# Feed-forward chunks of 8, 8, 8, 8, 8, 4 in place of 4, 8, 8, 8, 8, 8, and pool pieces two units later

## The chip, the cores and the metric

The kernel runs on the 8 cores of one Trainium2 chip, one launch, every core on its own tokens with no traffic between cores. The metric is the device time of the slowest core in microseconds (us), the median of several runs.

## What is computed

x has 4 sequences of 2048 tokens with 2048 channels. One layer: RMS norm; one combined input projection whose columns are three parts of a short gated convolution mixer (1024 wide), the values of a pooling mixer (1024 wide, trailing windows of 2, 4, 8, 16 tokens) and two gates; the mixers' outputs are gated, added, and projected back onto the residual. Then

```
h2 = rmsnorm(x, norm2_g)
x  = x + (silu(h2 @ w_gate) * (h2 @ w_up)) @ w_down     # 2048 -> 5632 -> 2048
return rmsnorm(x, final_g)
```

The change concerns the order in which the 5632 feed-forward channels (44 blocks of 128, `NF`) are computed and summed, the last RMS norm by its place behind them, and the start of the first half by its pool pieces.

## The kernel before

Each core has 1024 tokens, kept as two token halves of 512, with channels on the partitions: x is 16 channel blocks (`NB`) of 128 x 512 for each half. Work is cut into units, numbered by `unit_plan` (line 37): 16 units of the input projection (`cv`, `vb`, `b`), 16 gate units, 8 units of the output projection (`wo`), then feed-forward units. A unit is 1 MB of bf16 weights, loaded by a DMA that GpSimd issues into one of three or four places (`load_weights`, line 1880), three units ahead.

Most units are done by a Strassen-Winograd scheme: the two column blocks, the two halves of the contraction and the two token halves make a 2 x 2 by 2 x 2 product, computed with 7 products in place of 8. A product is 8 matmuls of 128x512 (4 for a down group of a chunk of 8). The sums of weight blocks (`weight_sum`, line 965) and of activation blocks (`act_sum`, `merge_sum`, `first_norm_sum`) are made ahead on VectorE (DVE); copies from bank to bank that seed the partial sums are on ScalarE (ACT, lines 1604, 1624, 1639: `cp1`, `cp2`, `cp3`); `difference` (line 1118) and `fourth_block` (1136), `third_block`, `second_block` on DVE finish a group. `period` (line 659) is the order on TensorE (PE): products 1, 6, 2, 7 of one group between products 5, 4, 3 of the group before. Product 4 waits for `difference`, product 3 for `fourth_block`. DVE's side of a period is `group` (line 1222), whose gaps are filled by `spare_work` from a plan made in Python (`sum_plan`, line 218): per unit and gap, which weight sums, activation sums, convolution taps and pool pieces come there. `POOL_STEPS` says how many pool pieces stand in each of the five gaps of a unit. In pool halves 0 and 1 a piece is a shifted addition (line 1039) or the last step, which takes the mean minus the token itself (lines 1044 to 1050).

The feed-forward is done in chunks (`CHUNKS`): for each block f of a chunk a unit `ff` computes gate and up (56 matmuls), and then `dn` units multiply the chunk's activations with w_down and add all 16 channel blocks to the residual in place, group after group (28 matmuls for a chunk of 8; line 1105 on DVE and lines 1974 and 1980 on GpSimd, `POOL` in the profile, do the additions). The first unit of the next chunk stands ahead of a chunk's `dn` units. Of the first chunk the four units 40 to 43 are plain (64 matmuls each), because the norm's factor comes late. The chunk of four is the first one, and its down projection is plain too: 16 pairs of block products of 4 matmuls per token half, in a loop of its own in `tensor_program`, added by `down_plain` (line 1363).

The last chunk has no `dn` units. Its down projection is plain (`last_down`): 16 blocks of half 0, then 16 blocks of half 1, 8 matmuls each, each block into one PSUM bank with a rotation of six banks from the third block on. `last_residual` (DVE, line 1105) adds each block to the residual, `last_square` (ACT, line 1788) squares it, and `add_last_square` (GpSimd, line 1959) adds the squares one after another, `SF += square`, for blocks 1 to 14 of half 0 and 1 to 12 of half 1; the squares go through a ring of six buffers. The rest of the squares, and `SF`, are summed over the partitions by matmuls with ones (`final_sum`, line 565), which PE reaches after block 1 of half 1 (for half 0) and at its very end (for half 1). `final_factor` (ACT) makes the factor, `final_vector` (DVE, line 1376) and `final_gpsimd` (line 1987) the results, and SP writes them out. GpSimd's order is: all adds of half 0, then the adds of half 1 with the final products of half 0 two blocks behind.

The first part of `last_down` (6 of the 8 matmuls of blocks 0 to 4 of half 0) fills the places between the last products of the last `ff` unit; the second part waits for the last activations.

Of the kernel before, what the change touches and what calls it, by code (L numbers as in the profile page):

```python
# [19 lines left out]
NB = 16  # L20
# [3 lines left out]
CHUNKS = (4, 8, 8, 8, 8, 8)  # L24
# [8 lines left out]
def dn_groups(c):  # L33
    return 16 // CHUNKS[c]
# [21 lines left out]
def job_plan():  # L56
# [3 lines left out]
    return jobs + [(u, 4096) for u in UNITS[32:]]  # L60
# [11 lines left out]
def pack_weights(inputs):  # L72
# [18 lines left out]
    for key, n in JOBS:  # L91
# [22 lines left out]
        elif kind == "dl":  # L114
            rows = [(F0[key[1]] + f) * 128 for f in range(8)]
            blk = np.concatenate([w_down[r:r + 128, b * 128:(b + 1) * 128] for b in range(4 * key[2], 4 * key[2] + 4)
                                  for r in rows], axis=1)
        else:
            _, c, u = key
            ng, n2 = dn_groups(c), CHUNKS[c] // 2  # L120
# [14 lines left out]
            if n >= 4 and u[0] != "dl" and u[:2] != ("dn", 0) and not (u[0] == "ff" and u[1] == 0)]  # L135
N_FF0 = 40
N_DL = len(UNITS) - 4
# [18 lines left out]
def groups_of(n):  # L156
    u = UNITS[n]
    return range(dn_groups(u[1])) if u[0] == "dn" else range(1)
# [6 lines left out]
SEG_FIRST = [(4, 0), (N_FF0 + NPL, 0), (N_FF0 + NPL + 3, 0)]  # L165
# [47 lines left out]
POOL_STEPS = {4: (0, 1, 1, 1, 1), 7: (0, 0, 0, 0, 1), 8: (1, 0, 1, 0, 1), 9: (1, 0, 1, 0, 0),  # L213
# [4 lines left out]
def sum_plan():  # L218
# [3 lines left out]
    line, taps, slow = [("h", 3), ("w", 4, 2), ("h", 2), ("w", 4, 3)], [], [("pt", j, k) for j in range(2) for k in range(2)]  # L222
# [72 lines left out]
def build(counts):  # L295
# [13 lines left out]
    with ExitStack() as es:  # L309
# [30 lines left out]
        LD = signal("last_weights_landed", 16)  # L340
# [63 lines left out]
        def quadv(n):  # L404
            v = ba(RAW[wslot(n)], 4096).rearrange("p (q k c) -> p q k c", q=4, k=8)
            return {"11": v[:, 0], "12": v[:, 1], "21": v[:, 2], "22": v[:, 3]}

        def weight(n, name):
# [7 lines left out]
            return ba(SUM_AT[n, i], 1024).rearrange("p (k c) -> p k c", k=8)  # L416
# [44 lines left out]
        def last_dn(c):  # L461

            if c == 0:
                return "dp", NB - 1
            n = max(i for i, u in enumerate(UNITS) if u[:2] == ("dn", c))
            return "p", n, dn_groups(c) - 1, 3
# [176 lines left out]
        def first_bank_free(pe, n, g):  # L643
# [7 lines left out]
            elif n == N_FF0 + NPL + 3:  # L651
                pe.wait_ge(VD.h, VD.at("dp", 13))
            else:
                if n == N_FF0 + NPL + 4:
                    pe.wait_ge(VD.h, VD.at("dp", 14))
# [52 lines left out]
        def first_output_unit(pe):  # L708
# [45 lines left out]
        def tensor_program(pe):  # L754
# [85 lines left out]
            last_products(pe, 44, 0)  # L840

            for i in range(NB):
                if i == NB - 1:
                    product(pe, 47, 0, 1)
                u, t = divmod(i, 8)
                n = 45 + u
                gq, e = divmod(t, 2)
                B = (6, 3, 0)[i % 3]
                w = ba(RAW[wslot(n)], 4096).rearrange("p (e q g k d) -> p e q g k d", e=2, q=2, g=4, k=2)
                pe.wait_ge(LW[wslot(n)].h, LW[wslot(n)].at(n))  # L850
                if i == 0:
                    pe.wait_ge(VD.h, VD.at("act", 3, 0))
                elif i == 2:
                    pe.wait_ge(AD.h, AD.at("c12", 44, 0))
                elif i > 2:
                    pe.wait_ge(VD.h, VD.at("dp", i - 3))
# [11 lines left out]
            last_down(pe, 0, 1, rot[1], range(6))  # L868
            product(pe, N_DL - 1, 0, 4)
            pe.wait_ge(AD.h, AD.at("c12", N_DL - 2, 0))  # L870
            last_down(pe, 0, 2, rot[2], range(6))
            product(pe, N_DL - 1, 0, 3)
            for b in range(3, 5):
                last_down(pe, 0, b, rot[b], range(6))
# [32 lines left out]
        def last_down(pe, h, b, B, ks):  # L907
            u = b // 4
            n = N_DL + u
            if u < 3:  # L910
                pe.wait_ge(LW[wslot(n)].h, LW[wslot(n)].at(n))
            else:
                pe.wait_ge(LD.h, LD.at(n))
            w = ba(RAW[wslot(n)] if u < 3 else PCS[0], 4096).rearrange("p (b f d) -> p b f d", b=4, f=8)[:, b % 4]
            run(pe, bank(B), lambda k: w[:, k, :],
                lambda k: actv(slot_of(PAIR0[LAST_C] + k // 2), ("1" if k % 2 == 0 else "2") + str(h + 1)), ks, 0,
                7).then_inc(MM.h, MM.up("dl", h, b, ks[-1]))
# [78 lines left out]
        def act_sum(v, pair, i):  # L996
            name, a, c, op = BSPEC[i]
            sl = slot_of(pair)
            v.wait_ge(VD.h, VD.at("act", 2 * pair + (i > 0), 1))
            if i in (1, 2):  # L1000
# [216 lines left out]
        def block_of(n, g):  # L1217

            u = UNITS[n]
            return u[1] if u[0] == "wo" else u[2] * dn_groups(u[1]) + g  # L1220
# [142 lines left out]
        def down_plain(v, i):  # L1363

            b = 4 * (i // 8) + (i % 8) // 2 + 8 * (i % 2)
            B = (6, 3, 0)[i % 3]
            v.wait_ge(MM.h, MM.at("dp", i))
            x = x1v[:, :, b, :]
            v.tensor_tensor(out=x, in0=two(B), in1=x, op=ALU.add).then_inc(VD.h, VD.up("dp", i))

# [8 lines left out]
        def last_residual(v, h, b):  # L1379
            v.wait_ge(MM.h, MM.at("dl", h, b, 7))  # L1380
            add_residual(v, h, b, bank(last_banks()[h * NB + b]), ("dl", h, b))

        def vector_program(v):
# [62 lines left out]
            first_conv_taps(v, 1, 1)  # L1446
            first_bu(v, 1, (2, 3))
# [40 lines left out]
            last_blocks(v, 44, 0)  # L1488
            for i in range(NB):
                down_plain(v, i)  # L1490
                if i == 0:
                    act_sum(v, 2, 0)
                elif 8 <= i < 12:
                    weight_sum(v, 47, i - 8)
            for n, g in GROUPS:
                if n >= 47:
# [89 lines left out]
        def seed_second_bank(a, n, g):  # L1586
# [8 lines left out]
            elif n == N_FF0 + NPL + 3:  # L1595
                a.wait_ge(VD.h, VD.at("dp", 13))
# [5 lines left out]
            if n == N_FF0 + NPL + 4:  # L1602
                a.wait_ge(VD.h, VD.at("dp", 14))
            a.copy(out=bank(Y), in_=bank(X)).then_inc(AD.h, AD.up("cp1", n, g))  # L1604

        def seed_third_bank(a, n, g):
# [12 lines left out]
            elif n == N_FF0 + NPL + 3:  # L1619
# [5 lines left out]
            if was is not None and n not in (N_FF0 + NPL, N_FF0 + NPL + 3):  # L1625
# [48 lines left out]
        def behind_second(a, n, g):  # L1674
# [15 lines left out]
            elif kind == "ff":  # L1690
# [4 lines left out]
                elif n == N_FF0 + NPL:  # L1695
                    a.wait_ge(VD.h, VD.at("act", 2, 1))
                a.activation(out=tS[p], in_=bank(Y), func=AF.Silu).then_inc(AD.h, AD.up("c12", n, g))  # L1697
# [116 lines left out]
        def scalar_program(a):  # L1814
# [65 lines left out]
        def load_weights(g, n):  # L1880
# [241 lines left out]
```

## Time and profile before

| what | us |
|---|---|
| median of 3 runs | 1448.89 (1448.69 to 1449.14) |
| profiled execution | 1450.47 |
| its span (slowest core, 7) | 1448.9 |
| spans of the 8 cores | 1446.1 to 1448.9 |
| PE busy | 1419.8 (98%) |
| DVE busy | 824.1 (57%) |
| ACT busy | 415.7 (29%) |
| POOL busy | 284.3 (20%) |
| matmuls of line 531, 128x512 | 6368 |

The mean granted TensorE clock is 0.994 to 0.995 on all cores. "L531" is line 531 of the kernel, the helper in which every matmul but those with ones is issued; PE is TensorE, PEld its weight loads, POOL GpSimd. Granted clock 1.00 is the 2.4 GHz level, 0.50 the 1.2 GHz level.

### The profile page before, as it was taken

The numbers are of one execution on the slowest core, as the hardware profiler recorded it, in microseconds if no ns is written. First come the engines' busy times: TensorE is split into PE (matmuls) and PEld (weight loads), VectorE is DVE, ScalarE is ACT, GpSimd is POOL, SyncE is SP. The second block draws the span as 40 slices with busy tenths as digits, with TensorE's granted clock in tenths as the row PEclk, the third lists the DMA queues.
The fourth block names the chain that finished last, engine by engine and source line by source line (L and its number), as shares of the span: only waits on it lengthen the run. The fifth ranks groups of instructions, "written<-read, shape, count | busy, mean of one in ns | idle before, by whom it ended". The sixth has DMA issues, their size and how long they took to land.

```text
span 1448.9 us, 22127 instructions; the slowest of 8 cores (1446.1 to 1448.9 us)
## 1 busy us (share of the span) xinstructions
PE 1419.8 (98%) x6848; PEld 646.3 (45%) x6848; DVE 824.1 (57%) x1261; ACT 415.7 (29%) x717; POOL 284.3 (20%) x291
## 2 busy tenths in 40 slices
PE   8999999999999999999999999999999999999995
PEld 3444444444444444444444444444444444444442
DVE  4995676655455555466654655465546554654345
ACT  3512222222222234331122332233223322332143
POOL 1500000000000036530000430043004300330066
PEclk9999999999999999999999999999999999999997
DMA  9934425544454587525444454444444544444435
GB/s 235 172 64 88 82 50 101 94 81 77 84 98 87 111 200 156 95 44 103 74 87 88 82 93 88 88 81 95 88 87 81 95 86 88 83 92 88 84 73 211
DMA packets 27039, 143.18 MB, mean 99 GB/s; under 512 B 3120, under 2 KB 3376, under 8 KB 12592
## 3 DMA queue, kind: packets, MB, share of 16 engines
q0 software_dynamic: 18432, 116.40, 44.4%
q1 hardware_dynamic: 8496, 25.37, 5.3%
q8 instruction: 61, 1.00, 0.3%
q14 instruction: 50, 0.41, 0.1%
HBM read 249.77 MB, written 8.39 MB: 178 GB/s over the span
## 4 chain that ended last, share of the span: by engine, by line
PE 94%; DMA 2%; DVE 2%; issue 1%; ACT 0%; DVEq 0%; SPq 0%; ACTq 0%
PE ps L531 93%; DMA arena<-x_t 2%; PE ps L565 1%; DVE arena L1376 0%; DVE arena L1320 0%; DVE arena L932 0%; DVE arena L1269 0%; DVE arena L1044 0%; DVE arena L1276 0%; DVE arena L982 0%; ACT arena L1543 0%; DVE arena L1039 0%; DVE arena L1296 0%; DVEq L309 0%; SPq L479 0%
## 5 line engine op out<-in xcount | busy, mean ns | idle before, releaser
L531 PE MATMUL ps<-arena 128*128 128x512 bf16 x6368 | 1380.1, 379 | 9.6 <-DVE arena L1269 2.9
L531 PEld LDWEIGHTS ps<-arena 128*128 128x128 bf16 x6368 | 622.1, 98 | 764.6 <-issue 20.9
L982 DVE TENSOR_TENSOR arena<-arena 128x1024 bf16<-128x1024 bf16 x368 | 259.7, 707 | 5.6 <-DVE arena L982 0.5
L1898 POOL DMA_DIRECT2D arena<-wpack x103 | 55.6, 540 | 855.8 <-PE ps L531 736.1
L1624 ACT COPY ps<-ps 128x512 f32<-128x512 f32 x108 | 61.7, 571 | 317.2 <-PE ps L531 298.2
L1136 DVE TENSOR_TENSOR arena<-ps,arena 128x512 f32<-128x512 f32 x100 | 69.2, 692 | 132.4 <-PE ps L531 132.2
L1604 ACT COPY ps<-ps 128x512 f32<-128x512 f32 x108 | 61.7, 571 | 280.4 <-PE ps L531 243.8
L1105 DVE TENSOR_TENSOR arena<-ps,arena 128x512 f32<-128x512 f32 x128 | 87.8, 689 | 86.4 <-PE ps L531 83.6
L1182 DVE TENSOR_TENSOR arena<-arena 128x512 bf16<-128x512 f32 x40 | 27.7, 692 | 132.0 <-ACT arena L1697 132.0
L1118 DVE TENSOR_TENSOR arena<-ps,arena 128x512 f32<-128x512 f32 x108 | 74.3, 688 | 40.6 <-PE ps L531 36.9
L1639 ACT COPY arena<-ps 128x512 f32<-128x512 f32 x108 | 64.0, 593 | 0.0
L1974 POOL TENSOR_TENSOR arena<-arena 128x512 f32<-128x512 f32 x32 | 50.3, 1572 | 49.2 <-DVE arena L1136 49.2
L1078 DVE TENSOR_TENSOR arena<-ps,arena 128x512 f32<-128x512 f32 x32 | 22.1, 692 | 65.4 <-PE ps L531 65.4
L1980 POOL TENSOR_TENSOR arena<-arena 128x512 f32<-128x512 f32 x32 | 41.8, 1307 | 55.1 <-ACT arena L1724 55.1
L1089 DVE SCALAR_TENSOR_TENSOR arena<-ps,prm,arena 128x512 f32<-128x512 f32 x32 | 24.0, 750 | 31.8 <-ACT arena L1666 19.4
L1951 POOL TENSOR_TENSOR arena<-arena 128x512 f32<-128x512 f32 x29 | 38.0, 1310 | 13.9 <-ACT arena L1651 13.0
L1162 DVE TENSOR_TENSOR arena<-ps,arena 128x512 bf16<-128x512 f32 x40 | 27.7, 692 | 22.7 <-PE ps L531 22.7
L1722 ACT ACTIVATE arena<-ps 128x512 f32<-128x512 f32 x40 | 23.9, 597 | 46.0 <-PE ps L531 46.0
L1959 POOL TENSOR_TENSOR arena<-arena 128x512 f32<-128x512 f32 x26 | 33.1, 1271 | 15.3 <-ACT arena L1788 12.3
L1697 ACT ACTIVATE arena<-ps 128x512 f32<-128x512 f32 x40 | 23.9, 597 | 40.9 <-PE ps L531 40.9
L1666 ACT ACTIVATE arena<-ps,prm 128x512 f32<-128x512 f32 x16 | 11.0, 687 | 74.0 <-PE ps L531 74.0
L1724 ACT COPY arena<-ps 128x512 f32<-128x512 f32 x38 | 22.2, 584 | 25.2 <-PE ps L531 25.2
(102 smaller groups left out, 578.9 us busy)
## 6 DMA issues: line engine op xcount, KB each, us to landing
arena<-wpack POOLq DMA_DIRECT2D x104, 1024.0 KB, 8.8
arena<-x_t SPq DMA_DIRECT2D x8, 1024.0 KB, 14.4
arena<-x_t SPq DMA_DIRECT2D x16, 512.0 KB, 6.0
out<-arena SPq DMA_DIRECT2D x32, 256.0 KB, 2.8
arena<-wpack POOLq DMA_DIRECT2D x16, 320.0 KB, 4.0
arena<-wpack POOLq DMA_DIRECT2D x8, 256.0 KB, 17.5
arena<-x_t SPq DMA_DIRECT2D x1, 128.0 KB, 2.5
prm<-sparams SPq DMA_DIRECT2D x1, 64.0 KB, 3.0
```

What stands on the lines that cost most here:

```text
L531: ins = pe.matmul(out, lhs(k), rhs(k), start=(k == first), stop=(k == last), skip_group_check=True)
L982: v.tensor_tensor(out=weight(n, name), in0=weight(n, a), in1=weight(n, c), op=op).then_inc(VD.h, VD.up("w", n, i))
L1105: v.tensor_tensor(out=x, in0=src, in1=x, op=ALU.add).then_inc(VD.h, VD.up(*key))
L1118: v.tensor_tensor(out=tD[p], in0=bank(banks_of(n, g)[2]), in1=tD[p], op=ALU.subtract).then_inc(VD.h, VD.up("f", n, g))
L1136: v.tensor_tensor(out=out, in0=bank(Y), in1=tD[p], op=ALU.add).then_inc(VD.h, VD.up("g", n, g))
L1604: a.copy(out=bank(Y), in_=bank(X)).then_inc(AD.h, AD.up("cp1", n, g))
L1624: a.copy(out=bank(Z), in_=bank(Y)).then_inc(AD.h, AD.up("cp2", n, g))
L1639: a.copy(out=tD[p], in_=bank(Y)).then_inc(AD.h, AD.up("cp3", n, g))
L1898: g.dma_start(out=ba(RAW[wslot(n)], sz), in_=wpack[:, off:off + sz]).then_inc(LW[wslot(n)].h, LW[wslot(n)].up(n))
L1951: g.tensor_tensor(out=S2[:, h, :], in0=S2[:, h, :], in1=tE[TE["sq2", h, b]], op=ALU.add).then_inc(GD.h, GD.up("sq2", h, b))
L1974: g.tensor_tensor(out=x, in0=tD[PAR[n, i]], in1=x, op=ALU.add).then_inc(GD.h, GD.up("c22", n, i))
L1980: g.tensor_tensor(out=x, in0=tE[PAR[n, i]], in1=x, op=ALU.add).then_inc(GD.h, GD.up("c11", n, i))
```

## The change

`CHUNKS` becomes 8, 8, 8, 8, 8, 4. With it:

- Chunk 0 has eight blocks: units 40 to 43 stay plain, units 44 to 47 are Strassen units like the others, and its down projection is four `dn` units of two groups, in the usual scheme. The plain loop for it on PE and `down_plain` on DVE go away, with the break in the scheme behind unit 44. The activation sums of the first two pairs (8) are put into DVE's gaps of unit 44.
- The last chunk has four blocks (`KL` = 4): its plain down projection has 4 matmuls per block, 2 of them (`KL - 2`) in the first part, and two weight units (`NDL` = 2) of eight channel blocks each in place of four. The load that was issued last, into the places of weight sums, is gone.
- The pool pieces of pool halves 0 and 1 move from the gaps of unit 4 to units 5 and 6, and `first_norm_sum(2)` from a gap of unit 4 to a place ahead of `first_bu` of half 1.
- In `first_output_unit` the last slice of product 6 of unit 32 goes ahead of product 1 of unit 33.

```diff
-CHUNKS = (4, 8, 8, 8, 8, 8)
+CHUNKS = (8, 8, 8, 8, 8, 4)
+KL = CHUNKS[-1]
+NDL = KL // 2
+DLB = NB // NDL
...
-        units += [("dn" if c + 1 < NCH else "dl", c, u) for u in range(8 // dn_groups(c))]
+        units += [("dn", c, u) for u in range(4)] if c + 1 < NCH else [("dl", c, u) for u in range(NDL)]
...
-POOL_STEPS = {4: (0, 1, 1, 1, 1), 7: (0, 0, 0, 0, 1), 8: (1, 0, 1, 0, 1), 9: (1, 0, 1, 0, 0),
+POOL_STEPS = {5: (0, 0, 1, 1, 1), 6: (1, 0, 0, 0, 0), 7: (0, 0, 0, 0, 1), 8: (1, 0, 1, 0, 1), 9: (1, 0, 1, 0, 0),
...
-    line, taps, slow = [("h", 3), ("w", 4, 2), ("h", 2), ("w", 4, 3)], [], [("pt", j, k) for j in range(2) for k in range(2)]
+    line, taps, slow = [("h", 3), ("w", 4, 2), ("w", 4, 3)], [], [("pt", j, k) for j in range(2) for k in range(2)]
...
+        if n == N_FF0 + NPL:
+            line += [("a", p, i) for p in range(NPL // 2) for i in range(4)]
...
             product(pe, 32, 0, 2, range(7))
+            product(pe, 32, 0, 6, range(7, 8))
             product(pe, 33, 0, 1)
-            product(pe, 32, 0, 6, range(7, 8))
             product(pe, 32, 0, 2, range(7, 8))
...
             period(pe, 44, 0, early=True)
-            last_products(pe, 44, 0)
-
-            for i in range(NB):
...
-                for h in range(2):
-                    ins = run(pe, bank(B + h), lambda k: w[:, e, k % 2, gq, k // 2, :],
-                              lambda k: actv(slot_of(k // 2), "%d%d" % (k % 2 + 1, h + 1)), range(4), 0, 3)
-                ins.then_inc(MM.h, MM.up("dp", i))
-            for n in range(47, N_DL):
+            for n in range(45, N_DL):
                 for g in groups_of(n):
-                    period(pe, n, g, early=n == 47)
+                    period(pe, n, g)
 
             rot = last_banks()
-            last_down(pe, 0, 0, rot[0], range(6))
+            last_down(pe, 0, 0, rot[0], range(KL - 2))
             product(pe, N_DL - 1, 0, 5)
...
             for b in range(NB):
                 if b >= 5:
                     last_bank_free(pe, rot, b)
-                last_down(pe, 0, b, rot[b], range(6 if b < 5 else 0, 8))
+                last_down(pe, 0, b, rot[b], range(KL - 2 if b < 5 else 0, KL))
             pe.wait_ge(VD.h, VD.at("act", 43, 1))
             for b in range(NB):
                 last_bank_free(pe, rot, NB + b)
-                last_down(pe, 1, b, rot[NB + b], range(8))
+                last_down(pe, 1, b, rot[NB + b], range(KL))
                 if b == 1:
                     final_sum(pe, 0)
             final_sum(pe, 1)
...
             first_conv_taps(v, 1, 1)
+            first_norm_sum(v, 2)
             first_bu(v, 1, (2, 3))
...
             load_behind(g, N_DL - 1)
-            off, sz = JOFF[UNITS[N_DL + 3]]
-            g.wait_ge(MM.h, MM.at("p", N_DL - 1, 0, 3))
-            g.dma_start(out=ba(PCS[0], sz), in_=wpack[:, off:off + sz]).then_inc(LD.h, LD.up(N_DL + 3))
```

`add_last_square`, `last_square`, `final_sum`, `ONES_LAST` (which squares go to the ones matmuls) and the division of the final products between DVE and GpSimd are not changed. The rest of the diff changes waits to the new order.

## Rows read from the trace of the kernel before

**Rows 1.** The page: the chain that ended last by engine, and the costliest group.
```profile
PE 94%; DMA 2%; DVE 2%; issue 1%; ACT 0%; DVEq 0%; SPq 0%; ACTq 0%
...
L531 PE MATMUL ps<-arena 128*128 128x512 bf16 x6368 | 1380.1, 379 | 9.6 <-DVE arena L1269 2.9 <-DVE arena L1118 2.5 <-DMA arena<-wpack 2.5
```
**Rows 2.** Chain in order of time (start us, us, what), from the feed-forward on.
```profile
618.09 783.90 PE ps L531 x3632
1401.99 1.72 PE ps L565 x4
1403.71 24.17 PE ps L531 x112
1427.88 3.45 PE ps L565 x8
```
**Rows 3.** Timeline, PE (start, us; idle before and its releaser in brackets).
```profile
94.30 7.07 PE L531 MATMUL ps<-arena 128*128 128x512 bf16 x32 [0.18 <-DVE arena L932]
...
106.43 12.14 PE L531 MATMUL ps<-arena 128*128 128x512 bf16 x48 [2.53 <-DVE arena L1118]
...
518.66 7.71 PE L531 MATMUL ps<-arena 128*128 128x512 bf16 x35 [0.75 <-ACT ps L1624]
```
**Rows 4.** Windows: PE, PEld, DVE, ACT, POOL busy, PE clock, DMA share, GB/s.
```profile
103.90:106.40 2.50, 0.00 (x0) 0.00 (x1) 2.40 (x6) 0.00 (x0) 0.00 (x0) 0.98 0.00 0
106.40:109.80 3.40, 3.37 (x9) 1.22 (x10) 1.66 (x4) 0.00 (x0) 0.00 (x0) 0.51 0.00 0
109.80:113.00 3.20, 3.20 (x16) 1.44 (x15) 0.69 (x1) 1.07 (x2) 0.53 (x1) 1.00 0.11 10
```
**Rows 5.** Timeline, DVE: units 4 and 5, and unit 32.
```profile
97.08 2.36 DVE L932 TENSOR_TENSOR arena<-arena 128x2048 bf16<-128x2048 bf16 x2
...
102.15 1.23 DVE L1039 TENSOR_TENSOR arena<-arena 128x1039 f32<-128x1039 f32 x1
...
103.91 1.22 DVE L1044 SCALAR_TENSOR_TENSOR arena<-arena 128x1024 bf16<-128x1024 f32 x1
...
515.29 1.10 DVE L993 TENSOR_TENSOR arena<-arena 128x512 bf16<-128x512 bf16 x3 [0.17 <-DVE arena L1101]
```
**Rows 6.** Timeline, POOL, from the last down projection on.
```profile
1380.09 18.24 POOL L1959 TENSOR_TENSOR arena<-arena 128x512 f32<-128x512 f32 x13 [4.22 <-ACT arena L1788]
...
1398.59 1.27 POOL L1959 TENSOR_TENSOR arena<-arena 128x512 f32<-128x512 f32 x1 [0.26 <-ACT arena L1788]
1407.68 6.94 POOL L1959 TENSOR_TENSOR arena<-arena 128x512 f32<-128x512 f32 x5 [7.82 <-ACT arena L1788]
...
1422.52 4.10 POOL L1959 TENSOR_TENSOR arena<-arena 128x512 f32<-128x512 f32 x3
```
**Rows 7.** Timeline, DVE, at the start of half 1.
```profile
1407.11 0.75 DVE L1376 SCALAR_TENSOR_TENSOR arena<-arena,prm,ps 128x512 f32<-128x512 f32 x1 [0.88 <-ACT arena L1803]
...
1408.38 0.74 DVE L1376 SCALAR_TENSOR_TENSOR arena<-arena,prm,ps 128x512 f32<-128x512 f32 x1
```
**Rows 8.** Windows of the tail; the last row is of PE alone (busy, clock, DMA).
```profile
1380.00:1398.30 18.30, 18.30 (x86) 8.33 (x85) 7.92 (x12) 7.95 (x13) 16.49 (x13) 1.00 0.37 66
...
1407.70:1426.60 18.90, 18.90 (x89) 8.56 (x88) 13.17 (x21) 11.77 (x19) 17.61 (x14) 1.00 0.41 154
...
1434.00:1437.00 3.00, 0.00 (x0) 0.52 0.86 318
```
**Rows 9.** Durations: line 1959 (min/median/max ns), groups (busy us, mean ns), weight loads.
```profile
L1959 POOL TENSOR_TENSOR arena<-arena x26: 1266/1270/1280, 1380.1 to 1425.3; 128x512 f32<-128x512 f32 x26
...
L982 DVE TENSOR_TENSOR arena<-arena 128x1024 bf16<-128x1024 bf16 x368 | 259.7, 707 | 5.6 <-DVE arena L982 0.5
...
L1974 POOL TENSOR_TENSOR arena<-arena 128x512 f32<-128x512 f32 x32 | 50.3, 1572 | 49.2 <-DVE arena L1136 49.2
...
L1002 DVE TENSOR_TENSOR arena<-arena 128x512 bf16<-128x512 bf16 x64 | 25.8, 423 | 5.7 <-DVE arena L1182 2.8
...
arena<-wpack POOLq DMA_DIRECT2D x104, 1024.0 KB, 8.8
```

More of the change, by code:

```diff
@@ L59, in job_plan @@
         jobs += [(("gate", j), 4096), (("mix", j), 1280)]
-    return jobs + [(u, 4096) for u in UNITS[32:]]
+    return jobs + [(u, 512 * CHUNKS[u[1]] if u[0] == "dn" else 4096) for u in UNITS[32:]]
 JOBS = job_plan()
@@ L114, in pack_weights @@
         elif kind == "dl":
-            rows = [(F0[key[1]] + f) * 128 for f in range(8)]
-            blk = np.concatenate([w_down[r:r + 128, b * 128:(b + 1) * 128] for b in range(4 * key[2], 4 * key[2] + 4)
+            rows = [(F0[key[1]] + f) * 128 for f in range(KL)]
+            blk = np.concatenate([w_down[r:r + 128, b * 128:(b + 1) * 128] for b in range(DLB * key[2], DLB * key[2] + DLB)
                                   for r in rows], axis=1)
@@ L134 @@
 STRASSEN = [n for n, u in enumerate(UNITS)
-            if n >= 4 and u[0] != "dl" and u[:2] != ("dn", 0) and not (u[0] == "ff" and u[1] == 0)]
+            if n >= 4 and u[0] != "dl" and not (u[:2] == ("ff", 0) and u[2] < NPL)]
 N_FF0 = 40
-N_DL = len(UNITS) - 4
+N_DL = len(UNITS) - NDL
 LAST_C = NCH - 1
@@ L157, in groups_of @@
     u = UNITS[n]
-    return range(dn_groups(u[1])) if u[0] == "dn" else range(1)
+    return range(2) if u[0] == "dn" else range(1)
 GROUPS = [(n, g) for n in STRASSEN for g in groups_of(n)]
@@ L415, in weight @@
                 return q["21"]
[L416 removed]
+            k = 8 if UNITS[n][0] != "dn" else CHUNKS[UNITS[n][1]]
+            return ba(SUM_AT[n, i], 128 * k).rearrange("p (k c) -> p k c", k=k)
         def actv(slot, op):
@@ L650, in first_bank_free @@
                 pe.wait_ge(VD.h, VD.at("act", 3, 1))
-            elif n == N_FF0 + NPL + 3:
-                pe.wait_ge(VD.h, VD.at("dp", 13))
-            else:
-                if n == N_FF0 + NPL + 4:
-                    pe.wait_ge(VD.h, VD.at("dp", 14))
+            elif n == N_FF0 + NPL + 1:
+                pe.wait_ge(VD.h, VD.at("act", 1, 1))
+            else:
                 sig = C11_BY[UNITS[was[0]][0]]
@@ L839, in tensor_program @@
             period(pe, 44, 0, early=True)
[L840 to L861 removed]
+            for n in range(45, N_DL):
                 for g in groups_of(n):
[L863 removed]
+                    period(pe, n, g)
             rot = last_banks()
[L866 removed]
+            last_down(pe, 0, 0, rot[0], range(KL - 2))
             product(pe, N_DL - 1, 0, 5)
[L868 removed]
+            last_down(pe, 0, 1, rot[1], range(KL - 2))
             product(pe, N_DL - 1, 0, 4)
             pe.wait_ge(AD.h, AD.at("c12", N_DL - 2, 0))
[L871 removed]
+            last_down(pe, 0, 2, rot[2], range(KL - 2))
             product(pe, N_DL - 1, 0, 3)
             for b in range(3, 5):
[L874 removed]
+                last_down(pe, 0, b, rot[b], range(KL - 2))
             pe.wait_ge(VD.h, VD.at("act", 43, 0))
@@ L999, in act_sum @@
             v.wait_ge(VD.h, VD.at("act", 2 * pair + (i > 0), 1))
+            if pair < NPL // 2:
+                v.wait_ge(VD.h, VD.at("act", 2 * pair + 1, 0))
+                v.wait_ge(GD.h, GD.at("sc2", 0, 15))
             if i in (1, 2):
@@ L1361, in ff_normed @@
                             in1=tS[p], op=ALU.mult).then_inc(VD.h, VD.up("act", f, h))
[L1363 to L1369, printed above, removed]
         def final_vector(v, h, b):
@@ L1487, in vector_program @@
             weight_sum(v, 44, 3)
[L1488 to L1494, printed above, removed]
             for n, g in GROUPS:
-                if n >= 47:
+                if n >= 44:
                     group(v, n, g)
@@ L1594, in seed_second_bank @@
                 a.wait_ge(VD.h, VD.at("act", 3, 1))
-            elif n == N_FF0 + NPL + 3:
-                a.wait_ge(VD.h, VD.at("dp", 13))
+            elif n == N_FF0 + NPL + 1:
+                a.wait_ge(VD.h, VD.at("act", 2, 1))
+                a.wait_ge(AD.h, AD.at("silu", 2, 1))
             elif n == 4:
@@ L1624, in seed_third_bank @@
             a.copy(out=bank(Z), in_=bank(Y)).then_inc(AD.h, AD.up("cp2", n, g))
-            if was is not None and n not in (N_FF0 + NPL, N_FF0 + NPL + 3):
+            if was is not None and n not in (N_FF0 + NPL, N_FF0 + NPL + 1):
                 kind = UNITS[was[0]][0]
@@ L1696, in behind_second @@
                     a.wait_ge(VD.h, VD.at("act", 2, 1))
+                elif n == N_FF0 + NPL + 1:
+                    a.wait_ge(VD.h, VD.at("act", 3, 0))
                 a.activation(out=tS[p], in_=bank(Y), func=AF.Silu).then_inc(AD.h, AD.up("c12", n, g))
@@ L1903, in load_behind @@
             for n in range(m + 3, m + 5):
-                if n < len(UNITS) and n != N_DL + 3 and n > 7 and before_in_slot(n) == m:
+                if n < len(UNITS) and n > 7 and before_in_slot(n) == m:
                     load_weights(g, n)
@@ L2034, in gpsimd_program @@
             second_norm_factor(g, 0)
-            for m in range(42, 47):
-                load_behind(g, m)
+            load_behind(g, 42)
+            load_behind(g, 43)
             for n, i in GROUPS:
-                if n >= 47:
+                if n >= 45:
                     prev = prev_of(n, i)
@@ L2041, in gpsimd_program @@
                         down_fourth(g, *prev)
-                    if i == 0 and n > 47:
+                    if i == 0:
                         load_behind(g, n - 1)
```

39 lines of the change are left out of this document (14 added, 25 removed).

## Prediction, made before the changed kernel ran

> **What bounds the kernel now.** I read the busy shares and the groups of the page first, then the chain of waits in order of time, then the waits on PE, and then each stretch where the chain leaves PE. PE holds 94% of the chain that ended last, and nearly all of it is line 531, 6368 matmuls of 128x512 [rows 1]. From 618.09 us to 1401.99 us the chain is one piece: 3632 matmuls in 783.90 us, no wait, so 0.2158 us each [rows 2]. In that stretch a matmul fewer is 0.2158 us fewer. Three places are different, and the change touches all of them.
>
> The first is units 4 and 5. PE waited 2.53 us for `difference` (line 1118) [rows 3], and then ran at a granted clock of 0.51 (the 1.2 GHz level) from 106.4 to 109.8 us; by 109.8 it was 1.00 again [rows 4]. About eight matmuls took some 0.427 us in place of 0.2158: 8 x 0.21 = 1.7 us. The place costs 2.5 + 1.7 = 4.2 us. What was late is a queue on DVE: norm sums, pool steps (lines 1039 and 1044) and weight sums all stand ahead of line 1118 [rows 5].
>
> The second is unit 32: PE waited 0.75 us for line 1624, the copy that seeds the third bank [rows 3].
>
> The third is the tail. There PE looks busy to the last ones sum [rows 2], but POOL is as full: 13 adds of squares of half 0 run back to back, 18.24 us, and from 1407.68 us twelve adds of half 1, with two final products between them, fill the time to 1426.62 us [rows 6]. Before the ones sum of half 0 POOL is done 2.1 us early (1399.86 against 1401.99); before that of half 1, 1.3 us early (1426.6 against 1427.88). So POOL's slack in the tail is 3.4 us in all.
>
> **The change, part by part.**
>
> *Matmuls.* Before, the feed-forward has 4 x 64 plain + 40 x 56, a plain down of 128, 4 x 224 and a last down of 256: 3776. After: 256 + 2240 + 5 x 224 + 128 = 3744. That is 32 fewer: -32 x 0.2158 = -6.9 us if PE bounds everywhere. Units 44 to 48 and their down groups then look like those of the later chunks, which run in the stretch without a wait. They add eight groups' copies on ACT and two adds for each group on POOL (that of line 1974 takes 1.57 us, [rows 9]), and take off sixteen two-bank adds of DVE. All this lies beside PE; if the cover failed, PE would wait at `cp1` or `difference`. Eight activation sums (0.42 us each, [rows 9]) come ahead of unit 44's `difference`; it is then needed 16 matmuls (3.5 us) after the last product of unit 44, and I count the delay as 1.5 us: hidden. The weight loads are as many and as large. The last one has no place of its own any more: it goes out behind product 4 of the last unit but one, some 14 us before the point Z below, and is first used 5 us after it; a load lands in 8.8 us [rows 9]. Nothing for that.
>
> *Units 4 to 6.* With the norm sum moved ahead of `first_bu` and the four pool pieces moved to units 5 and 6, DVE issues for unit 4: norm sum 3 (2.4), halo, four weight sums (0.7 each, [rows 9]), ending near 99 us. `difference` of unit 4 then waits for PE alone (some 100.4) and is needed at 103.8. Product 7 of unit 4 comes 16 matmuls after 94.30 us [rows 3], at 97.75, and its sums are ready at some 97.2; that is the thinnest cover. In unit 5 and 6 I laid the pool pieces (1.2 and 1.6 us) one by one between `difference`, `fourth_block`, `third_block` and `second_block`: DVE ends unit 5's list about 1 us late and has it back in unit 6. ACT's `pool_halo` of unit 6 waits for pool piece 1 to some 117.6 us, with nothing due behind it until 120. So -4.2 us; bounds 0 (the stall only moves) and -4.3.
>
> *Unit 32.* Eight matmuls now stand between product 6 and product 7 and cover the copy (0.57 us and its latencies). In exchange the last slice of product 6 comes 1.7 us earlier, and needs the first of the three merge sums that start at 515.29 us [rows 5]: done at 515.75 against 515.5. 0.75 - 0.25 leaves -0.5 to -0.6 us. Take -0.6.
>
> *The tail.* Call Z the moment at which PE starts the second part of block 0 of half 0 (after `act` of 43). Before: 114 matmuls before 1401.99, so Z = 1401.99 - 24.6 = 1377.4. Ahead of Z there are now 3744 - 128 + 10 = 3626 matmuls in place of 3776 - 256 + 30 = 3550: 76 more, +16.4 us. With the two gains above Z moves by +16.4 - 4.2 - 0.6 = +11.6 us. For the time to pay, what follows Z must shrink by more than that. PE's share does: 118 matmuls in place of 226, -23.3 us. But every square is still added on POOL:
> - first add at Z + 2.7 (1380.09 before; the two blocks before it take as long), then thirteen more at the pitch of [rows 6], (18.24 - 1.27) / 12 = 1.414 us: the last ends at Z + 22.35;
> - PE has done all it may by Z + 62 x 0.2158 = Z + 13.4 and stands in its queue at the ones sum of half 0, with 14 blocks behind it: a wait of 9.1 us. Ones sum from Z + 22.5;
> - it takes 1.72 us at full clock [rows 2]. PE idle 2.5 us was followed by a clock of 0.51 [rows 4], and after the last ones sum an idle PE went from 1.00 to 0.5 by 1434 to 1437 us [rows 8]. So half clock: 3.44 us, to Z + 25.9;
> - from there to the first add of half 1: before 1407.68 - 1403.71 = 3.97 us (table load, factor, square; [rows 2, 6, 7]). Z + 29.9;
> - to the end of the twelfth add, with two final products between: 1407.68 to 1426.62, 18.94 us. Z + 48.85. DVE in that time has 13 residual adds and 10 final products at some 1.26 us a pair [rows 7], to about Z + 44; PE's 56 matmuls are paced by it and done near Z + 39. Neither is late;
> - the ones sums of half 1: 3.45 us at full clock. PE has been idle 10 us; taking half clock for the first 3.4 us, as after 106.4, 5.2 us. From Z + 49.0 to Z + 54.2;
> - from PE's end to the end of the span: 1448.9 - 1431.33 = 17.6 us, as before.
>
> Before, PE ended at Z + 53.9. So what follows Z shrinks by nothing (+0.3): the 23.3 us that PE saves there all turn into waits for POOL. The two waits are 9 and about 10 us long.
>
> *A rule of the skill that bears on this.* The adds have the same length, 1266 to 1280 ns, whether DVE is 43% or 70% busy beside them [rows 8, 9]. The Trainium skill (GPSIMD Engine Reference, section Key points) says that GpSimd shares its SBUF interfaces with VectorE and suffers from DVE instructions with two SBUF inputs; DVE's instructions of the tail take one input from PSUM. By the row nothing is added; by the rule a denser DVE could cost, which is rival 3.
>
> **Sum.** -6.9 (32 matmuls) - 4.2 - 0.6 + 23.3 (PE's gain after Z lost again) + 0.3 = +11.9 us. The profiled execution took 1450.47 us for a span of 1448.9; the sum gives 1462.4 beside it. The runs without a profile have the median 1448.89, 1.6 us lower; 1448.89 + 11.9 = 1460.8 us.
>
> **Rivals.**
> 1. The clock does not fall, or is back before the ones sums (a stall of 2.5 us did lower it, which speaks against). Then -1.7 - 1.75: 1457.3 us. 15%.
> 2. The stall of units 4 and 5 only moves, to product 7 of unit 4 or to unit 6, where pool pieces now stand: the change doesn't do there what it says. +4.2: 1465.0 us. The 0.5 us of cover speaks for it, 3.3 us of cover at `difference` against. 8%.
> 3. POOL's adds stretch beside the denser DVE of half 1, from 1.27 us toward the 1.57 us of the adds of line 1974 [rows 9], which stand beside other DVE work: 14 x 0.3 = +4.2: 1465.0 us. 7%.
> 4. Faster: POOL keeps up with PE. Then PE passes the ones sum of half 0 by Z + 15.1, DVE has the factor at + 3.4, and its 23 instructions (14.4 us), a square and one ones sum set the end of PE: Z + 34.7 in place of 53.9, and 1448.89 + 11.6 - 19.2 = 1441.3 us. It decides at the pitch: 27 pitches of POOL lie on the path, so only below 1.41 - 11.9 / 27 = 0.97 us would the time be that of before, and one add alone never took less than 1.266 us. 4%.
>
> The forecast itself has 60%; 6% are left to what I don't see. The range 1456.0 to 1465.0 takes in rival 1 and the bounds of the clock (ones sums of half 1 wholly at half clock: +1.7) and of units 4 to 6. What a measurement of this kernel can tell from no change is about 0.2%, 2.9 us. All cases but rival 4 and part of the rest are slower: slower 0.93, same 0.02, faster 0.05.
>
> **What would show it.** In the profile after: 6336 matmuls of 128x512; no wait of PE on line 1118 near 104 us, and clock 1.00 there; no wait on line 1624's copy at unit 32; one unbroken piece of PE from about 613 to 1402 us; then two waits of PE ahead of line 565, of 9 and about 10 us, released by POOL's line 1959, with a granted clock near 0.5 behind each; POOL's adds back to back at 1.40 us; DVE not full in between. It would be wrong if PE's chain ran through to the last ones sum with POOL idle between adds, or if a new wait stood in units 44 to 52, or if the pitch of the adds were another.

## The result, and the profile after

The changed kernel takes 1462.63 us in the median, against 1448.95 us of the kernel before: ratio 1.0093, 95% interval 1.0075 to 1.0111. It is slower by 13.7 us; 1460.8 us had been forecast, with a range of 1456.0 to 1465.0. The slowest core's span is 1460.9 us in a profiled execution of 1462.47 us. One of the changed kernel's four executions was slow (1699.83 us, some cores at a lower clock), so the medians of this document are over all executions and the ratios over the fast ones alone, whose medians here are 1462.47 and 1448.95 us, +13.5 us. In what follows a comparison of two traces goes from one mark to another, since the start differs from execution to execution (last section).

Line numbers have moved: line 533 is the helper of all matmuls but those with ones (531 before), 567 the ones sums (565), 1923 GpSimd's adds of squares (1959), 1084 the residual adds of DVE (1105), 1097 `difference` (1118), 1588 the copy `cp2` (1624), 1754 ScalarE's squares of the last norm (1788), 1347 DVE's final products (1376), 1951 those of GpSimd (1987). Kernels of single experiments differ by a few lines more, and their lines are named where they are shown.

First the waits of PE in the changed kernel (engine, line, what it waited for; us in total, times, longest). They answer to [rows 3].

```profile
PE ps L567 <- POOL arena L1923: 19.2, 2, 10.0
PE ps L533 <- ACT arena L1508: 2.0, 3, 0.9
PE ps L533 <- DVE arena L1248: 2.0, 2, 1.2
...
```

The three left out are shorter in total, none over 1.9 us. Neither `difference` of unit 4 nor the copy of unit 32 is among the six any more. In their place, two waits for GpSimd, 19.2 us. The timeline of PE and GpSimd in the tail says where they are; it answers to [rows 2, 6]. (Columns as there: start, us, what; idle before and who ended it.)

```profile
1390.03 19.63 POOL L1923 TENSOR_TENSOR arena<-arena 128x512 f32<-128x512 f32 x14 [15.94 <-ACT arena L1754]
...
1409.80 3.75 PE L567 MATMUL ps<-arena,ones 128*128 128x512 f32 x4 [9.22 <-POOL arena L1923]
1417.53 6.97 POOL L1923 TENSOR_TENSOR arena<-arena 128x512 f32<-128x512 f32 x5 [7.87 <-ACT arena L1754]
...
1432.40 4.08 POOL L1923 TENSOR_TENSOR arena<-arena 128x512 f32<-128x512 f32 x3
...
1436.63 6.71 PE L567 MATMUL ps<-arena,ones 128*128 128x512 f32 x8 [9.99 <-POOL arena L1923]
```

The ones sums of the kernel before, in the same view:

```profile
1401.83 1.88 PE L565 MATMUL ps<-arena,ones 128*128 128x512 f32 x4
...
1427.72 3.60 PE L565 MATMUL ps<-arena,ones 128*128 128x512 f32 x8
```

The fourteen adds of half 0 run back to back for 19.63 us. PE is through with all it may do 9.22 us before the last of them ends, stands at the ones sum, and does the same once more in half 1. The ones sums themselves take 3.75 and 6.71 us; before they took 1.88 and 3.60 in the timeline. (The chain [rows 2] has 1.72 and 3.45: it counts a piece from the end of the one before, and there the first matmul began 0.16 and 0.15 us earlier, beside the last one of line 531.) The windows give the reason (columns as in [rows 4]):

```profile
1400.60:1409.80 9.20, 0.00 (x0) 0.03 (x1) 0.69 (x1) 1.78 (x3) 8.20 (x7) 0.75 0.00 1
1409.80:1413.50 3.70, 3.70 (x5) 1.45 (x6) 0.00 (x0) 0.00 (x0) 0.00 (x0) 0.50 0.00 0
...
1417.50:1426.60 9.10, 9.05 (x42) 3.93 (x41) 9.10 (x16) 7.72 (x14) 8.50 (x7) 1.00 0.23 86
1426.60:1436.60 10.00, 0.04 (x1) 0.00 (x0) 6.11 (x10) 6.06 (x11) 9.28 (x9) 0.63 0.56 210
1436.60:1443.30 6.70, 6.67 (x8) 2.52 (x8) 0.00 (x0) 0.00 (x0) 2.33 (x2) 0.54 0.56 199
```

In both waits PE (first column after the length) does nothing and GpSimd (fifth) is busy nearly throughout; the granted clock falls during the wait and is at the 1.2 GHz level during the ones sum behind it. From 1417.5 to 1426.6 us PE, DVE and GpSimd are all full (9.05, 9.10 and 8.50 of 9.10 us). That DVE would not be full between the waits was one of the signs forecast, and it was missed for this stretch; but DVE's list was done at 1432.7 us, 3.8 us ahead of GpSimd's last add, so it did not set the time.

In the chain by engine, the page's part 4, PE has 91% of the span against 94% [rows 1]; GpSimd has 2%, ScalarE 1%, and issue 2% in place of 1%.

### The profile page after: what moved, and what is told of

Read it like the earlier page. It is cut to its first block, busy times and chain, and to the rows that moved or that the text cites. A ratio compares the mean times of both kernels' runs of the same rounds, so it can differ in the third digit from the quotient of the medians.

```text
span 1460.9 us, 22349 instructions; the slowest of 8 cores (1458.8 to 1460.9 us)
## 1 busy us (share of the span) xinstructions
PE 1409.9 (97%) x6684; PEld 644.3 (44%) x6816; DVE 840.7 (58%) x1309; ACT 432.5 (30%) x749; POOL 308.0 (21%) x307
## 4 chain that ended last, share of the span: by engine, by line
PE 91%; DMA 2%; issue 2%; DVE 2%; POOL 2%; ACT 1%; DVEq 0%; SPq 0%; ACTq 0%; POOLq 0%
PE ps L533 90%; POOL arena L1923 2%; DMA arena<-x_t 1%; PE ps L567 1%; DMA arena<-wpack 1%; DVE arena L1115 1%; DVE arena L1347 0%; ACT arena L1754 0%; ACT arena L1508 0%; DVE arena L1248 0%; DVE arena L1084 0%; DVE arena L1255 0%; DVE arena L958 0%; DVEq L312 0%; DVE arena L1299 0%
## 5 line engine op out<-in xcount | busy, mean ns | idle before, releaser
L533 PE MATMUL ps<-arena 128*128 128x512 bf16 x6205 | 1364.7, 379 | 12.4 <-ACT arena L1508 2.0
L958 DVE TENSOR_TENSOR arena<-arena 128x1024 bf16<-128x1024 bf16 x384 | 270.7, 706 | 5.4 <-DVE arena L958 0.5
L1588 ACT COPY ps<-ps 128x512 f32<-128x512 f32 x116 | 66.2, 570 | 327.1 <-PE ps L533 302.4
L1115 DVE TENSOR_TENSOR arena<-ps,arena 128x512 f32<-128x512 f32 x108 | 74.7, 691 | 136.5 <-PE ps L533 136.3
L1084 DVE TENSOR_TENSOR arena<-ps,arena 128x512 f32<-128x512 f32 x144 | 98.1, 687 | 85.7 <-PE ps L533 82.9
L1568 ACT COPY ps<-ps 128x512 f32<-128x512 f32 x116 | 66.1, 570 | 265.0 <-PE ps L533 231.5
L1097 DVE TENSOR_TENSOR arena<-ps,arena 128x512 f32<-128x512 f32 x116 | 79.7, 687 | 36.0 <-PE ps L533 33.5
L1938 POOL TENSOR_TENSOR arena<-arena 128x512 f32<-128x512 f32 x40 | 63.2, 1581 | 60.4 <-DVE arena L1115 55.1
L1603 ACT COPY arena<-ps 128x512 f32<-128x512 f32 x116 | 68.6, 591 | 0.0
L1944 POOL TENSOR_TENSOR arena<-arena 128x512 f32<-128x512 f32 x40 | 52.3, 1307 | 69.4 <-ACT arena L1690 69.4
L1057 DVE TENSOR_TENSOR arena<-ps,arena 128x512 f32<-128x512 f32 x32 | 22.1, 691 | 65.4 <-PE ps L533 65.4
L567 PE MATMUL ps<-arena,ones 128*128 128x512 f32 (+1 forms) x44 | 25.4, 705 | 19.2 <-POOL arena L1923 19.2
L1915 POOL TENSOR_TENSOR arena<-arena 128x512 f32<-128x512 f32 x29 | 38.0, 1312 | 13.9 <-ACT arena L1615 13.0
L1923 POOL TENSOR_TENSOR arena<-arena 128x512 f32<-128x512 f32 x26 | 33.1, 1272 | 27.0 <-ACT arena L1754 23.8
L1688 ACT ACTIVATE arena<-ps 128x512 f32<-128x512 f32 x40 | 23.9, 597 | 47.2 <-PE ps L533 47.2
L981 DVE TENSOR_TENSOR arena<-arena 128x512 bf16<-128x512 bf16 x80 | 32.2, 423 | 7.0 <-DVE arena L1161 3.1
L1690 ACT COPY arena<-ps 128x512 f32<-128x512 f32 x46 | 26.9, 585 | 30.0 <-PE ps L533 30.0
```

The lines of the kernel that those rows point to most:

```text
L533: ins = pe.matmul(out, lhs(k), rhs(k), start=(k == first), stop=(k == last), skip_group_check=True)
L958: v.tensor_tensor(out=weight(n, name), in0=weight(n, a), in1=weight(n, c), op=op).then_inc(VD.h, VD.up("w", n, i))
L1084: v.tensor_tensor(out=x, in0=src, in1=x, op=ALU.add).then_inc(VD.h, VD.up(*key))
L1097: v.tensor_tensor(out=tD[p], in0=bank(banks_of(n, g)[2]), in1=tD[p], op=ALU.subtract).then_inc(VD.h, VD.up("f", n, g))
L1115: v.tensor_tensor(out=out, in0=bank(Y), in1=tD[p], op=ALU.add).then_inc(VD.h, VD.up("g", n, g))
L1588: a.copy(out=bank(Z), in_=bank(Y)).then_inc(AD.h, AD.up("cp2", n, g))
```

## The experiments

Three questions: what each part of the change is worth, whether GpSimd's adds alone hold the tail, and what the chunks are worth without them. Each kernel was timed in turn with the kernel before on the same chip; the ratios below are to that kernel.

| kernel | median us | kernel before beside it | ratio, 95% |
|---|---|---|---|
| changed kernel | 1462.63 | 1448.95 | 1.0093 (1.0075 to 1.0111) |
| chunks only | 1467.46 | 1449.52 | 1.0126 (1.0108 to 1.0143) |
| early edits only | 1445.17 | 1449.52 | 0.9970 (0.9959 to 0.9982) |
| early edits only, again | 1444.82 | 1449.81 | 0.9969 (0.9957 to 0.9981) |
| changed, unit 32 as before | 1463.66 | 1449.81 | 1.0096 (1.0083 to 1.0110) |
| changed, no adds on GpSimd | 1444.47 | 1449.52 | 0.9965 (0.9951 to 0.9980) |
| before, no adds on GpSimd | 1449.51 | 1449.52 | 1.0000 (0.9990 to 1.0010) |
| changed, PE kept busy in its waits | 1459.43 | 1449.47 | 1.0068 (1.0048 to 1.0088) |
| changed, squares in bf16 on PE | 1444.42 | 1449.47 | 0.9966 (0.9955 to 0.9978) |
| the same, again | 1444.67 | 1449.81 | 0.9966 (0.9953 to 0.9980) |
| before, squares in bf16 on PE | 1452.30 | 1449.47 | 1.0019 (1.0009 to 1.0029) |
| changed, squares in bf16, half 1 evened out | 1442.51 | 1449.81 | 0.9950 (0.9936 to 0.9963) |

**Chunks alone, early edits alone.** The first takes the lines below back in the changed kernel, the second puts them into the kernel before.

```diff
-POOL_STEPS = {4: (0, 1, 1, 1, 1), 7: ...
+POOL_STEPS = {5: (0, 0, 1, 1, 1), 6: (1, 0, 0, 0, 0), 7: ...
...
-    line, ... = [("h", 3), ("w", 4, 2), ("h", 2), ("w", 4, 3)], ...
+    line, ... = [("h", 3), ("w", 4, 2), ("w", 4, 3)], ...
...
+            first_norm_sum(v, 2)
             first_bu(v, 1, (2, 3))
...
+            product(pe, 32, 0, 6, range(7, 8))
             product(pe, 33, 0, 1)
-            product(pe, 32, 0, 6, range(7, 8))
```

> The changed kernel with its early edits taken back: pool pieces and norm sum 2 again in unit 4, the last slice of product 6 of unit 32 again behind product 1 of unit 33. So only the chunks are changed. My theory: the change (+13.7 us) is a gain of 4.2 us at units 4 and 5, 0.6 us at unit 32, and a loss of 18.5 us by the chunks; this kernel takes about 1448.9 + 18.5 = 1467.4 us, with the 2.5 us wait of PE for `difference` of unit 4 and the half clock behind it back. Rival, the early edits are worth nothing and the chunks cost 13.7 us: 1462.6 us.

> The kernel before with the early edits alone (pool pieces and norm sum 2 moved, order at unit 32), chunks as before. My theory: -4.3 - 0.5 = -4.8 us, about 1444.1 us, since PE bounds everything between there and the end. Rival, worth nothing because something later gives it back: 1448.9 us.

Measured: chunks alone +17.9 us, early edits alone -4.4 us, together +13.6 by sum and +13.7 as the change. So the two parts add up, and the chunks cost what the theory said, less 0.6. The rival, that the early edits are worth nothing, is out: both intervals exclude its time. In the trace with the chunks alone the stall is back as it was in [rows 3] (line 1097 is `difference`):

```profile
104.89 12.21 PE L533 MATMUL ps<-arena 128*128 128x512 bf16 x48 [2.53 <-DVE arena L1097]
```

and in the one with the early edits alone PE runs over the place with no wait:

```profile
101.09 12.25 PE L531 MATMUL ps<-arena 128*128 128x512 bf16 x56
```

The second run of the early edits:

> The kernel before with the early edits alone, once more beside the others. By its first run 1445.2 us. If the new chunks are worth anything at all once GpSimd is out of the tail, this one stays above the run with squares in bf16, by 0.5 us or more; if the two are level, the 6.9 us of 32 matmuls are used up by DVE and ScalarE in half 1.

It gave -5.0 us. The two are level (1444.82 against 1444.67 for the squares in bf16): the latter case of that text.

**Unit 32 alone.**

> The changed kernel without the move of product 1 of unit 33: the last slice of product 6 of unit 32 again behind it; all else as in the change. My theory: PE waits 0.75 us for the copy again in place of none, +0.5 us, about 1463.1 us; rival, nothing measurable.

The wait for the copy (line 1588) is back in the waits of PE,

```profile
PE ps L533 <- ACT ps L1588: 0.8, 1, 0.8
```

and the ratio is 1.0096 against 1.0093, some 0.4 us, with intervals that overlap widely. The trace shows the wait; the time can't say that it costs.

**GpSimd's adds left out, in both kernels.** ScalarE's squares are made, GpSimd adds none of them, and PE's ones sum waits for ScalarE in place of GpSimd, and so does the reuse of the six buffers of squares; the last norm's sums lack these blocks, so the kernel's result is not the layer's.

```diff
-            pe.wait_ge(GD.h, GD.at("sqf", h, NB - 1 - k))
+            pe.wait_ge(AD.h, AD.at("sqf", h, NB - 1 - k))
...
-            for b in range(NB):
-                add_last_square(g, 0, b)
             for b in range(NB):
-                add_last_square(g, 1, b)
```

> The changed kernel without GpSimd's 26 adds of squares: the last norm's sums lack those blocks; PE waits for ScalarE's squares instead. My theory: GpSimd's adds alone hold PE in the tail, so its two waits of 9.2 and 10.0 us go, the clock stays up, and what sets the end is DVE's and ScalarE's list of half 1: about 1441 to 1443 us, 20 us under the changed kernel. Rival, the tail is held by DVE (its adds and final products are the same here) or by the output: it stays above 1455 us.

> The kernel before without GpSimd's 26 adds of squares (same part left out). My theory: before, the adds were ready 1 to 2 us ahead of PE and held nothing: 1448.9 us, within 0.5 us. Together with the run of the changed kernel without them this says what the chunks are worth when GpSimd is out of the way. Rival, the adds cost something in both kernels (shared SBUF side, say): some us under 1448.9 here too.

Before: no difference at all (ratio 1.0000), so there the adds were hidden. Changed: -18.2 us. The adds are then what holds the tail of the changed kernel, and nothing else of it holds as long. But 1444.5 us is above the 1441 to 1443 us that I expected, and the trace says why (PE in the tail; then windows with PE alone: busy, clock, DMA):

```profile
1418.60 6.54 PE L567 MATMUL ps<-arena,ones 128*128 128x512 f32 x8 [2.84 <-ACT arena L1754]
```

```profile
1415.80:1418.60 2.80, 0.00 (x1) 0.81 0.70 260
1418.60:1425.10 6.50, 6.50 (x8) 0.56 0.69 253
```

PE now waits 2.84 us for ScalarE's square, the clock falls even for that, and the ones sum takes 6.54 us on this core, the slowest, in place of 3.60: 2.9 us. Without the adds, and without the early edits' 4.4 to 5.0 us, the chunks are worth 0 to -0.7 us, not the -6.9 us of their 32 matmuls, and the intervals don't tell that from nothing. The window ahead of the ones sum (all engines, columns as in [rows 4]) says where the 6.9 us went: DVE is busy throughout, ScalarE nearly so, and PE only 2.03 of 5.10 us.

```profile
1413.50:1418.60 5.10, 2.03 (x9) 0.62 (x9) 5.10 (x9) 4.75 (x8) 1.52 (x2) 0.90 0.62 230
```

**PE kept busy in its waits.** Matmuls that serve nothing, 38 before the ones sum of half 0 and 40 before that of half 1.

```diff
                 if b == 1:
+                    last_bank_free(pe, rot, NB + 2)
+                    fill(pe, rot[NB + 2], 38)
                     final_sum(pe, 0)
+            pe.wait_ge(VD.h, VD.at("dl", 1, 10))
+            fill(pe, rot[NB + 10], 40)
             final_sum(pe, 1)
```

> The changed kernel with matmuls that do no work in PE's two waits of the tail: 38 of 128x512 ahead of the ones sum of half 0 and 40 ahead of that of half 1, each into a bank that is free. My theory: the ones sums ran at half clock because PE had stood idle (3.75 us for four matmuls, 6.71 us for eight, against 1.72 and 3.45 us before); with PE busy they take 1.7 and 3.5 us again: -5.3 us, about 1457.3 us, with the waits for GpSimd as the only loss left. Rival, the length of the ones sums has another cause (reading what GpSimd has just written, say): nothing gained, 1462.6 us.

```profile
1410.99 1.95 PE L567 MATMUL ps<-arena,ones 128*128 128x512 f32 x4 [1.03 <-POOL arena L1933]
...
1436.03 3.67 PE L567 MATMUL ps<-arena,ones 128*128 128x512 f32 x8 [1.55 <-POOL arena L1933]
```

The windows of the two (PE alone: busy, clock, DMA):

```profile
1411.00:1412.90 1.90, 1.90 (x5) 1.00 0.00 0
1436.00:1439.60 3.60, 3.57 (x8) 1.00 0.45 168
```

The ones sums take 1.95 and 3.67 us in place of 3.75 and 6.71, at a granted clock of 1.00 in place of 0.50 and 0.54: 4.8 us less, by the clock. That they read what GpSimd has just written, the rival, is still so here and costs next to nothing. From the first add of GpSimd to the end of the span it is 66.1 us (1391.20 to 1457.3) against 70.9 (1390.03 to 1460.9): also -4.8. The medians show -3.2 us, the ratios -3.6, where -5.3 was expected; the rest is inside their intervals and is left open.

**The squares off GpSimd.** ScalarE writes each square in bf16 into a ring of twelve buffers, and PE sums each with a matmul of its own.

```diff
-                g.tensor_tensor(out=SF[:, h, :], in0=SF[:, h, :], in1=sqb(h, b), op=ALU.add)...
+        def square_sum(pe, h, b):
+            pe.wait_ge(AD.h, AD.at("sqf", h, b))
+            pe.matmul(bank(6 + h), onesb[:, :], sqb(h, b), start=b == 0, stop=b == NB - 1,
+                      skip_group_check=True).then_inc(MM.h, MM.up("sqf", h, b))
```

> The changed kernel with the sum of squares of the last norm moved off GpSimd: ScalarE writes each square in bf16 into a ring of twelve, and PE sums each by one matmul with bf16 ones (0.216 us), three blocks behind in half 0 and six behind in half 1. GpSimd's 26 adds and the f32 ones sums go; 32 matmuls come. My theory: PE starts the factor of half 0 at Z + 17, DVE's 23 instructions and one square set the end of PE at some Z + 36: about 1442.3 us, 20 us under the changed kernel and 6.6 us under the kernel before. Rival, ScalarE becomes the bound (31 squares and 9 gains): some us more, up to 1447.

> The same edit on the kernel before (chunks 4, 8, 8, 8, 8, 8). My theory: there PE bounds the tail, GpSimd's adds were hidden, so the edit trades 12 f32 ones matmuls (5.2 us) for 32 of bf16 (6.9 us) and exposes the last residual, square and sum: +2 to +2.6 us, about 1451 us. With the run above: the chunks are worth about -9 us once GpSimd is out of the tail, and +18 us with it. Rival, moving the squares off GpSimd is good for both alike: 1442 us here too, and then the chunks have no part in it.

> The changed kernel with squares summed in bf16 on PE, once more beside the others on one chip. By its first run 1444.4 us; by the shift to the time before that all theories share, 0.3% to 0.4% under the kernel before.

The same edit costs the kernel before 2.8 us and gives the changed one 18.2 us. That it does opposite things to the two is the clearest sign that it is the chunk of four at the end, not the adds as such, that made GpSimd the bound. The figure of -9 us for the chunks in the second text was wrong in its making: it held the early edits too. Without them it is 1452.3 - 1444.4 - 4.4 to 5.0, so about 3 us for the chunks, where a bf16 sum is used in both. Against the best that the old chunks have (early edits, f32 adds on GpSimd), they are level.

What held this kernel above the 1442.3 us forecast is seen in the window between the factor of half 0 and that of half 1 (columns as in [rows 4]):

```profile
1408.30:1424.30 16.00, 12.91 (x57) 5.29 (x54) 15.76 (x25) 13.86 (x25) 3.82 (x3) 0.96 0.49 181
```

DVE is busy 15.76 of the 16 us and ScalarE 13.86, GpSimd only 3.82. In the last microseconds PE waits for ScalarE's squares (2.5 us in all).

**Half 1 evened out.** On top of it, four squares of half 1 go to GpSimd, and DVE's final products follow four blocks behind.

```diff
                 last_residual(v, 1, b)
-                if b >= 2:
-                    final_vector(v, 0, b - 2)
+                if b >= 4:
+                    final_vector(v, 0, b - 4)
...
+        def gpsimd_square(g, b):            # b in (3, 6, 9, 12)
+            x = x1v[:, 1, b, :]
+            g.wait_ge(VD.h, VD.at("dl", 1, b))
+            g.tensor_tensor(out=sqb(1, b), in0=x, in1=x, op=ALU.mult)...
```

> The changed kernel with squares summed in bf16 on PE, and its half 1 evened out: four of ScalarE's squares of half 1 (blocks 3, 6, 9, 12) are made by GpSimd, which is idle there, and DVE's final products of half 0 come four blocks behind the residual adds in place of two, so that DVE works while the factor is made. My theory: ScalarE (24 instructions back to back) and DVE (23) bounded half 1 alike; ScalarE loses 4 x 0.61 = 2.4 us, DVE fills some 1.5 us of idle time: -1.5 us against that kernel, about 1443.0 us. Rival, the factor and the ring of squares set the end: no change, 1444.4 us.

-2.2 us against its neighbour on the same chip, where -1.5 was expected: 1442.51 us, 0.5% under the kernel before and 1.4% under the changed one. It is the version that beats both. The intervals of this ratio and of the early edits alone (0.9950 and 0.9969) overlap, so that the new chunks are of use here is likely, not shown. Which of the two edits gave the 2.2 us was not parted, and the old chunks were not run with half 1 evened out and the early edits.

## Why the prediction was right, and where a term was off

*32 matmuls fewer.* The profile has 6336 weight loads of line 533 for 6368 before. Between the mark of the start (the weight load behind unit 2's plain matmuls) and the first residual add of the last down projection it is 1285.8 us before (92.15 to 1377.92) and 1297.5 after (90.39 to 1387.87): +11.7 us. Forecast for Z, a moment close ahead of that add: 76 matmuls later less the early gains, +11.6. There is no wait of PE between 520 and 1399 us, so units 44 to 52 brought none.

*Units 4 to 6.* The stall and the half clock behind it are gone, [rows 3, 4] against a granted clock of 1.00 from 90 to 120 us. Between the mark and the copy of `cp2` in unit 6 it is 32.6 us before (92.15 to 124.70) and 28.2 after (90.39 to 118.63): -4.3, forecast -4.2. Rival 2, that the stall only moves, is out.

*Unit 32.* Wait gone. From the mark to GpSimd's first weight load behind it it is 432.45 us before (92.15 to 524.60) and 427.63 after (90.39 to 518.02): -4.8, so 0.5 us beyond the -4.3; the time can't show it.

*The tail.* Waits of 9.22 and 9.99 us, forecast 9.1 and about 10. Fourteen adds in 19.63 us, forecast 22.35 - 2.7 = 19.65. From the first residual add to the end of the span it took 70.98 us before and 73.03 after: +2.05 us, where +0.3 was forecast. So the 23.3 us that PE saved there were lost as said, and 1.75 us more.

*The term that was mis-sized* is the one sentence "taking half clock for the first 3.4 us, as after 106.4, 5.2 us". On the slowest core the ones sums of half 1 ran at the low clock nearly throughout, 6.71 us at a granted clock of 0.54: +1.5 us. Those of half 0 took 3.75 us, forecast 3.44: +0.3. The kernel with PE kept busy parts the two causes: at a clock of 1.00 the same sums take 1.95 and 3.67 us. The clock thus costs 1.80 + 3.04 = 4.8 us where 1.72 + 1.75 = 3.5 was forecast, and the other 0.4 us or so is that a ones sum behind a wait is longer than its piece of the chain before. I had named "wholly at half clock: +1.7" as the bound of the range, and the slowest core came close to it. The other seven cores of the same execution, whose waits are as long, need only 5.06 to 6.18 us for the same eight matmuls. The shortest is core 3:

```profile
1436.91 5.06 PE L567 MATMUL ps<-arena,ones 128*128 128x512 f32 x8 [9.93 <-POOL arena L1923]
```

So a single row can't fix this term, not even for one and the same set of matmuls: it needs a spread, and the time goes by the slowest core. With +1.8 the sum is +13.7, against +13.5 to +13.7 between the medians and +13.8 between the traces (last section). The forecast lay low by this term; what could be measured of the other steps is within 0.2 us each.

*From the profiled execution to the median* the sum was taken from the median before, 1448.89, although the profiled execution took 1450.47; that was the right side. After, the two agree (1462.47 and 1462.63), so the gap of 1.6 us is most likely the late start of that one execution: its mark stands at 92.15 us. The kernel before without the adds, which takes as long, has its mark at 91.03 us and a profiled execution of 1449.41 us; from mark to end it is 1356.9 us, against 1356.8 us.

*Rival 1* (the clock does not fall) is out by the windows. *Rival 3* (adds stretched beside a denser DVE): the adds of the tail took 1261 to 1287 ns, against 1266 to 1280 before [rows 9]. The first five of half 1, beside a DVE that was full (9.10 of 9.10 us in a window above), took 6.97 us, against 6.94 beside a DVE that was 70% busy [rows 6, 8].

```profile
L1923 POOL TENSOR_TENSOR arena<-arena x26: 1261/1272/1287, 1390.0 to 1435.2; 128x512 f32<-128x512 f32 x26
```

The Trainium skill (GPSIMD Engine Reference, Key points) names contention with DVE instructions in a 2-port mode or with two SBUF inputs. The trace agrees as far as it goes: DVE's instructions of the tail take one input from PSUM, and no contention shows. So the rule gave this rival no support, and the prediction read too much into it; what DVE instructions with two SBUF inputs do to these adds no run here shows. *Rival 4* (GpSimd keeps up) is what the kernels without the adds make true by force; its price, 1441.3 us, was 3 us too low, again for the clock: PE still waited 2.84 us, and the ones sum behind it took 2.9 us more.

## What to carry to other kernels

Fewer matmuls at the very end of this kernel were worth nothing, because a serial chain on GpSimd (1.41 us an add) ran beside them. In such a case add up what each engine has to do between the last two synchronising points, and compare it with what the bound engine will have left, before shortening it. A wait of the matmul engine near the end was paid twice here, by itself and by the clock of what followed (4.8 us for two waits). And look at the slack of an engine that is full but not late: here 3.4 us of slack in 54 were the whole warning.

## What the runs showed of the hardware that I had not expected

- What a wait costs in clock differs from core to core, for the same work behind the same wait. In the changed kernel without the adds, eight f32 matmuls with ones behind a wait of 2.7 to 2.8 us took 6.54 us on core 1 (granted clock 0.56) and 5.17 to 5.56 us on the cores 0, 4, 5, 6 and 7. In the kernel before, 48 bf16 matmuls behind the 2.5 us wait for `difference` took 12.14 us on core 7 [rows 3], but only 10.52 us on the cores 1 and 6, with a granted clock of 1.00 from 106 to 110 us: there the same wait cost nothing in clock. Core 1:

```profile
105.61 10.52 PE L531 MATMUL ps<-arena 128*128 128x512 bf16 x48 [2.53 <-DVE arena L1118]
```

- With two waits as short as 1.03 and 1.55 us (PE kept busy) the ones sums ran at a clock of 1.00.
- The same weight load behind unit 2's matmuls is issued between 90.34 and 92.33 us in the thirteen traces of this study, whatever the kernel. Two single profiled executions differ by that much at their start alone; from this mark to the end of the span it is 1356.8 us before and 1370.5 after, +13.8, close to the +13.5 to +13.7 of the medians.
